# The scan loop of a two-layer hybrid block in another order: decay products behind the transposes, scores as their own item, squares at the end

## The chip, the cores and the metric

The kernel runs on one core of one Trainium2 chip, as one launch. The metric is the time on the device in microseconds; lower is better. The core's engines are TensorE (PE, with its weight loads PEld), VectorE (DVE), ScalarE (ACT), GpSimd (POOL) and SyncE (SP), which here only issues DMAs.

## The reference

One sequence of 1024 tokens of width 1024 goes through two layers in fp32. The first has three mixers side by side (a windowed attention, a state space mixer SSD and a gated delta rule GDN), an output projection, and a gated FFN; the second a full attention and a gated MLP. The change touches the part of the first layer where SSD's recurrence and the windowed attention are computed, chunk by chunk. Cut to that:

```python
# SSD, per chunk: a_cs = cumsum(dt * a); xc = xs * dt
lmat = lower_exp_diff(a_cs)                                   # exp(a_cs[i] - a_cs[j]), lower triangle
scores = einsum('bclhn,bcshn->bhcls', cc, bc) * lmat
y_diag = einsum('bhcls,bcshp->bclhp', scores, xc)
decay_states = exp(a_cs[..., -1:] - a_cs)
chunk_states = einsum('bclhn,bhcl,bclhp->bchpn', bc, decay_states, xc)
# scan over chunks: state * chunk_decay + new; y_off from the state before
y = (y_diag + y_off) + xs * d_skip
g = y * silu(z);  g = g * rsqrt(mean(g * g over a group of 256) + EPS) * norm_w
# windowed attention, per chunk of queries
s = q k^T / 8 - slope * dist;  p = softmax([s, sink])[..., :band];  o = p @ v
# GDN solves a unit lower triangular system per chunk and head (inverse by 32 x 32 blocks)
```

## The kernel before

The host program writes one list of items, `schedule(units)`; every engine's program walks this list in order and issues its own part of each item, so the list fixes each engine's queue. An engine that has no part in an item skips it. Semaphores do the rest: `side_product` waits for a product of PE in one of four PSUM banks that are given out in the list's order, and `side_consumed` for its being read; PE's `bank` waits until the product four places earlier has been read. The attention's scores go to two banks of the `gemm` group.

Tokens are worked on in NT = 8 tiles of 128 ("chunks"). Ahead of the loop all projections are made, and GDN's "pa", "rk", "rj". Then comes the loop over c with these items:

- "sa" c: PE makes the decay's exponents of chunk c in two products of four heads (bc0, bc1; L1576, L1582). ACT takes eight exponentials into E (L2058) and copies their last columns to ed (L2063). POOL makes xc, first xs times dts (L1301), then, once ed is there, xc times ed (L1303). E and xc have two buffers each, so chunk c+2's wait for the readers of chunk c.
- "sg" c: PE multiplies the group factors (L1588), DVE multiplies them into E (L2716, L2717).
- "yd" c: PE multiplies E and xc (L1650), DVE adds the product to mixs (L2782), and this also releases POOL's part of "st".
- "st" c: PE makes the chunk's state (L1653), DVE adds it to Sst (L2785). POOL multiplies xs by dskip (L1306), waits for yd's product to be read, adds mixs (L1308) and multiplies by the gate zs (L1310), which is the event `gated`. ACT waits for `gated` and takes two sums of squares (L2069). POOL also issues one DMA at this item, of a sum of FFN weights that is used much later.
- "yo" c: PE multiplies the state before (L1644); DVE scales the product into mixs and scales the state (L2777, L2778).
- "as" c: PE makes the attention's scores (L1539, L1544), DVE the row maxima amx and their negative anm (L2676 to L2679), ACT four exponentials with sums and one of the sink (L2031, L2036).
- "ap" c: PE transposes the probabilities (L1552), ACT copies them (L2041, L2043), DVE makes 1/sum (L2682, L2683). "ao" c: PE multiplies by v (L1565), DVE scales the result (L2689).
- "inv" n: one of 31 steps of the inverse of all 32 x 32 blocks at once, two DVE operations (L2726, L2728) on (31-n)(n+1) elements; the last one is followed by a copy. Its result goes to DRAM and back through SP, and "gx" (ACT expands it into X and XT) starts the next stage.

SP loads zs for chunk c once chunk c-2 is gated, and the next stage's weights behind the loop.

Of the kernel before, what the change touches and what calls it, by code (L numbers as in the profile page):

```python
# [19 lines left out]
ALU = mybir.AluOpType  # L20
# [5 lines left out]
NT = T // P  # L26
# [166 lines left out]
def schedule(units):  # L193

    by = {u["kind"]: n for n, u in enumerate(units)}
    s, late, begun = [], [], set()
# [30 lines left out]
    steps = iter(range(31))  # L227
    s += [("sa", 0), ("as", 0), ("sg", 0), ("sa", 1), ("yo", 0)]
    for c in range(NT):
        more = c + 1 < NT  # L230
        if more:
            s += [("yd", c), ("ap", c), ("st", c), ("sg", c + 1), ("as", c + 1), ("ao", c), ("yo", c + 1)]
            s += [("sa", c + 2)] * (c + 2 < NT) + [("inv", n) for n in islice(steps, (5, 5, 5, 5, 5, 6, 0)[c])]
        else:
            s += [("gi", 0), ("gx", 0), ("yd", c), ("ap", c), ("ly", (0, 5)), ("gx", 1), ("st", c), ("lx", (0, 5)), ("ao", c)]
            s += [("ly", (0, 6)), ("ly", (1, 5)), ("lx", (0, 6)), ("lx", (1, 5)), ("uw", 0), ("gx", 2)]
# [106 lines left out]
def build_program(nc, a, out):  # L343
# [7 lines left out]
    prod, n = {}, 0  # L351
# [6 lines left out]
    for it in sched:  # L358
        kind, j = it
# [40 lines left out]
    for x, it in enumerate(sched):  # L400
        kind, j = it
# [7 lines left out]
        elif kind == "tk":  # L409
            n = unit_of[j[0], j[1:3]]  # L410
# [4 lines left out]
    for it in sched:  # L415
        kind, j = it
# [104 lines left out]
    with ctx:  # L521
# [67 lines left out]
        amx = sbuf("amx", [4], 221.5)  # L589
        anm = sbuf("anm", [4], 221.5625)  # L590
# [605 lines left out]
        def _(pool):  # L1196


            step = Steps(pool, N["pool_step"])
# [44 lines left out]
            for it in sched:  # L1244
# [32 lines left out]
                elif kind == "pa":  # L1277
# [16 lines left out]
                    step(gp.tensor_tensor(h64(kb[z][:]), h64(qkv[:, c, 256:512]), widen(beta[:, c, :], 64), ALU.mult), "rec_kb")  # L1294
                elif kind == "sa":
                    c, z = j, j % 2
# [33 lines left out]
        def _(pe):  # L1330
# [128 lines left out]
            for it in sched:  # L1459
# [61 lines left out]
                elif kind in ("convT", "zT", "avT", "v2T", "viT", "q2T"):  # L1521
# [8 lines left out]
                    transposed(it, lambda h, src=src: [src[:, (4 * h + i) * P:(4 * h + i + 1) * P] for i in range(4)])  # L1530
                elif kind == "as":
                    if j == 0:
# [227 lines left out]
        def _(act):  # L1760
# [161 lines left out]
            for it in sched:  # L1922
# [128 lines left out]
                elif kind == "sa":  # L2051
# [11 lines left out]
                    step(af(ed[:, c, 0:8], E[z][:, :, P - 1], ACT.Copy), "ed_ready")  # L2063
                elif kind == "st":
                    c, z = j, j % 2
# [178 lines left out]
        def _(dve):  # L2244
# [250 lines left out]
            for it in sched:  # L2495
# [178 lines left out]
                elif kind == "as":  # L2674
                    gemm_product(dve, it)
                    step(v.reduce_max(amx[:], gemm_bank(it).rearrange("p (i n) -> p i n", i=4), axis=AX))  # L2676
                    step(v.scalar_tensor_tensor(out=amx[:], in0=amx[:], scalar=0.125, in1=sinkb[:], op0=ALU.mult, op1=ALU.max))
                    step(v.tensor_scalar(anm[:], amx[:], -1.0, None, ALU.mult))
                    step(v.tensor_tensor(ads[:], sinkb[:], amx[:], ALU.subtract), "att_max")  # L2679
# [225 lines left out]
```

## Time and profile before

| | |
|---|---|
| time, median of 3 runs | 2184.69 us (2183.87 to 2184.88) |
| time of the profiled execution | 2183.6 us |
| its span | 2181.5 us |
| busy share of the span | PE 95%, DVE 59%, ACT 44%, POOL 46% |
| granted TensorE clock, mean | 0.982 of full speed |
| the loop over the eight chunks | about 360 to 480 us of the span |

The span is the profiled execution from its first to its last instruction; the 2.1 us between it and the execution's own time lie around it. All places in time are microseconds from the span's start. A share of the whole says little about a loop of 5% of the span; the loop is read by itself.

### The profile page before, as it was taken

What the parts mean: (1) busy time and instruction counts of PE and PEld (TensorE: products, weight loads), DVE (VectorE), ACT (ScalarE), POOL (GpSimd) and SP (SyncE); (2) the same over time, 40 slices, a digit from 0 to 9 for tenths busy, and PEclk for the clock granted to TensorE, in tenths of its full rate; (3) what the DMA queues carried; (4) which work ended last, traced back from release to release, by engine and by line L of the source; (5) the groups of instructions that cost most, each with busy time, mean ns of one, the idle gap of its engine ahead of it and who ended that gap; (6) DMA issues with size and microseconds to landing.
All of it is one profiled execution on the core that took longest, in us unless ns stands there. A gap on an engine that the chain in (4) does not pass through costs nothing. (4 is left out here: it accounts for less than half of the span.)

```text
span 2181.5 us, 30041 instructions
## 1 busy us (share of the span) xinstructions
PE 2082.7 (95%) x10677; PEld 1755.5 (80%) x10685; DVE 1289.4 (59%) x1872; ACT 955.8 (44%) x1693; POOL 992.9 (46%) x723
## 2 busy tenths in 40 slices
PE   8999999889998999999999998989999999999997
PEld 7888877778786788888888877779998888887886
DVE  4443604867447743434469797789998864225522
ACT  4332215566224434343445655258884444443011
POOL 2333434444246688888850212210003469884344
PEclk9999998999999999999999999999999999999999
DMA  5233412363612122222245424210001112323331
GB/s 165 76 98 112 141 58 47 64 133 54 160 58 87 30 59 68 78 68 78 68 155 145 151 82 145 98 30 1 2 1 44 30 39 57 105 91 107 106 126 77
DMA packets 185892, 179.49 MB, mean 82 GB/s; under 512 B 27556, under 2 KB 147088, under 8 KB 184336
## 3 DMA queue, kind: packets, MB, share of 16 engines
q1 hardware_dynamic: 157568, 107.51, 17.1%
q10 hardware_dynamic: 19216, 46.99, 5.8%
q0 software_dynamic: 8960, 23.07, 4.8%
q8 instruction: 86, 1.41, 0.3%
q14 instruction: 62, 0.51, 0.1%
HBM read 150.81 MB, written 49.81 MB: 92 GB/s over the span
## 5 line engine op out<-in xcount | busy, mean ns | idle before, releaser
L1222 POOL TENSOR_SCALAR w_hi<-w_raw 128x1024 fp32r<-128x1024 f32 x67 | 76.5, 1141 | 467.9 <-issue 313.6
L1364 PE MATMUL gemm<-h_hi,w_hi 128*128 128x512 f32 x688 | 272.8, 396 | 4.5 <-POOL h_lo L1276 4.5
L1366 PE MATMUL gemm<-h_hi,w_lo 128*128 128x512 f32 x688 | 269.1, 391 | 0.0
L1365 PE MATMUL gemm<-h_lo,w_hi 128*128 128x512 f32 x688 | 269.0, 391 | 0.0
L968 POOL TENSOR_TENSOR w_lo<-wsum,w_hi 128x512 fp32r<-128x512 f32 x160 | 214.6, 1341 | 100.4 <-ACT w_hi L1841 92.4
L1841 ACT ACTIVATE w_hi<-wsum 128x512 fp32r<-128x512 f32 x171 | 108.5, 634 | 183.5 <-POOL wsum L959 95.0
L968 POOL TENSOR_TENSOR w_lo<-w_raw,w_hi 128x512 fp32r<-128x512 f32 x86 | 117.7, 1368 | 137.7 <-ACT w_hi L1841 133.1
L1225 POOL TENSOR_TENSOR w_lo<-w_raw,w_hi 128x1024 fp32r<-128x1024 f32 x67 | 166.1, 2480 | 5.6
L1446 PE MATMUL gemm<-h_hi,w_hi 128*128 128x512 f32 x416 | 161.9, 389 | 0.0
L1447 PE MATMUL gemm<-h_lo,w_hi 128*128 128x512 f32 x416 | 161.8, 389 | 0.0
L1448 PE MATMUL gemm<-h_hi,w_lo 128*128 128x512 f32 x416 | 161.8, 389 | 0.0
L1364 PEld LDWEIGHTS gemm<-h_hi,w_hi 128*128 128x128 f32 x688 | 129.9, 189 | 33.9 <-issue 8.2
L1366 PEld LDWEIGHTS gemm<-h_hi,w_lo 128*128 128x128 f32 x688 | 129.9, 189 | 27.5
L1365 PEld LDWEIGHTS gemm<-h_lo,w_hi 128*128 128x128 f32 x688 | 130.0, 189 | 25.5
L959 POOL TENSOR_TENSOR wsum<-w_raw,w_raw 128x512 f32<-128x512 f32 x96 | 129.4, 1348 | 7.5
L1271 POOL TENSOR_TENSOR wt<-h_lo 128x512 f32<-128x512 f32 x12 | 18.9, 1576 | 212.8 <-DVE aoT L2851 208.0
L2304 DVE SCALAR_TENSOR_TENSOR cacc<-cin,cols,cacc 128x1024 f32<-128x1024 f32 x42 | 65.6, 1561 | 84.1 <-ACT cacc L1800 83.1
L2370 DVE TENSOR_TENSOR ca<-m,gemm 128x512 f32<-128x512 f32 x32 | 22.0, 688 | 146.8 <-ACT m L1909 146.7
L1841 ACT ACTIVATE w_hi<-w_raw 128x512 fp32r<-128x512 f32 x130 | 82.4, 634 | 48.2 <-PE gemm L1448 36.0
L1446 PE MATMUL gemm<-cmb,w_hi 128*128 128x512 f32 x240 | 94.0, 392 | 2.9 <-POOL w_lo L968 2.9
L1448 PE MATMUL gemm<-cmb,w_lo 128*128 128x512 f32 x240 | 94.1, 392 | 0.0
L1447 PE MATMUL gemm<-cmb,w_hi 128*128 128x512 f32 x240 | 94.0, 392 | 0.0
(494 smaller groups left out, 5371.2 us busy)
## 6 DMA issues: line engine op xcount, KB each, us to landing
w_raw<-in_w_in SPq DMA_DIRECT2D x60, 512.0 KB, 4.0
down_sums<-in_ffn_w_down POOLq DMA_DIRECT2D x24, 768.0 KB, 7.2
w_raw<-in_ffn_w_gate SPq DMA_DIRECT2D x22, 512.0 KB, 4.1
w_raw<-in_ffn_w_up SPq DMA_DIRECT2D x22, 512.0 KB, 4.1
w_raw<-down_sums SPq DMA_DIRECT2D x44, 256.0 KB, 2.7
w_raw<-in_ffn_w_down SPq DMA_DIRECT2D x44, 256.0 KB, 2.9
w_raw<-in_w_out SPq DMA_DIRECT2D x16, 512.0 KB, 3.7
sig_spill<-quad ACTq DMA_DIRECT2D x5, 1024.0 KB, 3.9
```

The costliest lines, as they stand in the source:

```text
L959: step(ops.tensor_tensor(wsum[sum_of[n]["buf"]][:], x, y, op), "w_sum" if who == "pool" else "w_sum_v")
L968: ops.tensor_tensor(quarter(wlo, slot), x, quarter(whi, slot), ALU.subtract).then_inc(w_split, 1)
L1222: gp.tensor_scalar(hi[:], raw[key % 4][:], 1.0, 0.0, ALU.mult, ALU.add).then_inc(pool_hi, 1)
L1225: gp.tensor_tensor(lo[:], raw[key % 4][:], hi[:], ALU.subtract).then_inc(w_split, 1)
L1364: mm(o, hi[:, k, m], act[0][:, k, t], start=k == 0, stop=False)
L1365: mm(o, hi[:, k, m], act[1][:, k, t], start=False, stop=False)
L1366: last = mm(o, lo[:, k, m], act[0][:, k, t], start=False, stop=k == kt - 1)
L1446: mm(o, hi[:, k, :], b[0], start=k == 0, stop=False)
L1447: mm(o, hi[:, k, :], b[1], start=False, stop=False)
L1448: last = mm(o, lo[:, k, :], b[0], start=False, stop=k == 3)
L1841: step(af(quarter(whi, slot), x, ACT.Copy), "w_quarter_hi")
L2304: step(v.scalar_tensor_tensor(out=buf[:], in0=cin[:, i:i + T], scalar=cols[:, wcol:wcol + 1], in1=buf[:], op0=ALU.mult, op1=ALU.add), "con ...
```

## The change

- "sa" now holds only PE's decay products and ACT's exponentials. POOL's part is an item of its own, "sx".
- "as" now holds only DVE's and ACT's part. PE's score products are an item of their own, "ax"; the key of their banks stays ("as", c).
- ACT's squares leave "st" and become the item "sq" at the end of a step.
- A step's order was yd, ap, st, sg, as, ao, yo, sa, inv, and becomes yd, ap, sa, inv, sg, ax, as, st, sx, ao, yo, sq. In it sa, sx are for chunk c+2, and sg, ax, as, yo for c+1. Five (once six) inverse steps stand at inv in steps 0 to 5.
- anm, the negated maximum, is made by -2 amx + amx in place of a multiplication by -1.

```diff
-    s += [("sa", 0), ("as", 0), ("sg", 0), ("sa", 1), ("yo", 0)]
+    s += [("sa", 0), ("sx", 0), ("ax", 0), ("as", 0), ("sg", 0), ("sa", 1), ("sx", 1), ("yo", 0)]
     for c in range(NT):
         more = c + 1 < NT
         if more:
-            s += [("yd", c), ("ap", c), ("st", c), ("sg", c + 1), ("as", c + 1), ("ao", c), ("yo", c + 1)]
-            s += [("sa", c + 2)] * (c + 2 < NT) + [("inv", n) for n in islice(steps, (5, 5, 5, 5, 5, 6, 0)[c])]
+            s += [("yd", c), ("ap", c)] + [("sa", c + 2)] * (c + 2 < NT) + [("inv", n) for n in islice(steps, (5, 5, 5, 5, 5, 6, 0)[c])]
+            s += [("sg", c + 1), ("ax", c + 1), ("as", c + 1), ("st", c)] + [("sx", c + 2)] * (c + 2 < NT)
+            s += [("ao", c), ("yo", c + 1), ("sq", c)]
         else:
-            s += [("gi", 0), ("gx", 0), ("yd", c), ("ap", c), ("ly", (0, 5)), ("gx", 1), ("st", c), ("lx", (0, 5)), ("ao", c)]
+            s += [("gi", 0), ("gx", 0), ("yd", c), ("ap", c), ("ly", (0, 5)), ("gx", 1), ("st", c), ("sq", c), ("lx", (0, 5)), ("ao", c)]
...
-                elif kind == "sa":
+                elif kind == "sx":
                     c, z = j, j % 2
                     if c == 0:
                         side_consumed(pool, (("rj", NT - 1), "kq1"))
...
-                elif kind == "as":
+                elif kind == "ax":
+                    it = ("as", j)
                     if j == 0:
                         for kd in (("aq", 0), ("aq", 1), ("ak", 0)):
                             gemm_consumed(pe, unit_of[kd])
...
-                elif kind == "st":
+                elif kind == "sq":
                     c, z = j, j % 2
                     act.wait_ge(N["gated"], c + 1)
...
-                    step(v.tensor_scalar(anm[:], amx[:], -1.0, None, ALU.mult))
+                    step(v.scalar_tensor_tensor(out=anm[:], in0=amx[:], scalar=-2.0, in1=amx[:], op0=ALU.mult, op1=ALU.add))
```

## Rows read from the trace of the kernel before

**Rows 1.** The page: the span, and PE's busy time (share) and instructions.

```profile
span 2181.5 us, 30041 instructions
PE 2082.7 (95%) x10677; PEld 1755.5 (80%) x10685; DVE 1289.4 (59%) x1872; ACT 955.8 (44%) x1693; POOL 992.9 (46%) x723
```

**Rows 2.** Timeline of PE, "yd" products: start, length, engine, line, operation [idle before].

```profile
368.25 1.97 PE L1650 MATMUL side<-xc,E 128*128 128x64 f32 x16 [0.66 <-DVE E L2717]
...
384.22 1.90 PE L1650 MATMUL side<-xc,E 128*128 128x64 f32 x16
...
452.17 1.90 PE L1650 MATMUL side<-xc,E 128*128 128x64 f32 x16
...
466.68 1.89 PE L1650 MATMUL side<-xc,E 128*128 128x64 f32 x16
```

**Rows 3.** Who waited for whom in 360 to 480: us in total, times, longest.

```profile
POOL xc L1303 <- ACT ed L2063: 48.0, 8, 7.0
ACT mixs L2069 <- POOL xs L1310: 40.6, 8, 5.7
```

**Rows 4.** Timeline of 395 to 425, ACT and POOL in one period.

```profile
401.65 1.04 POOL L1303 TENSOR_TENSOR xc<-xc,ed 128x512 f32<-128x512 f32 x1 [6.23 <-ACT ed L2063]
...
403.92 1.56 POOL L1306 TENSOR_TENSOR xs<-xs,dskip 128x512 f32<-128x512 f32 x1
...
405.56 1.26 POOL L1308 TENSOR_TENSOR xs<-xs,mixs 128x512 f32<-128x512 f32 x1
...
406.90 1.27 POOL L1310 TENSOR_TENSOR xs<-xs,zs 128x512 f32<-128x512 f32 x1
...
408.26 0.42 ACT L2069 ACTIVATE mixs<-xs 128x256 f32<-128x256 f32 x1 [5.50 <-POOL xs L1310]
...
412.23 3.17 ACT L2058 ACTIVATE E<-side,nacs 128x128 f32<-128x128 f32 x8
```

**Rows 5.** Timeline of PE, one period from "sa" to "yo".

```profile
382.01 0.38 PE L1576 MATMUL side<-negb,identb 128*128 128x512 bf16 x1
...
385.96 1.04 PE L1552 MATMUL side<-con,asb 128*128 128x128 f32 x8
387.39 1.13 PE L1653 MATMUL side<-xc,Bt 128*128 128x256 f32 x4 [0.39 <-ACT E L2058]
388.73 0.71 PE L1588 MATMUL side<-BC 128*128 128x128 f32 x4 [0.20 <-DVE mixs L2782]
389.49 1.03 PE L1544 MATMUL gemm<-akT,aqT 128*128 128x256 f32 x4
...
393.16 1.08 PE L1644 MATMUL side<-Sst,BC 128*128 128x256 f32 x4
```

**Rows 6.** DVE: the inverse's line (ns min/median/max, first and last start), one maximum.

```profile
L2726 DVE TENSOR_TENSOR w_raw<-AB,w_raw x31: 191/357/427, 385.1 to 455.6; 128x31 f32<-128x31 f32 x2, 128x60 f32<-128x60 f32 x2, 128x87 f32<-128x87 f32 x2, 128x112 f32<-128x112 f32 x2
...
419.86 1.22 DVE L2676 TENSOR_REDUCE amx<-gemm 128x4 f32<-128x1024 f32 x1 [0.45 <-PE gemm L1544]
```

**Rows 7.** POOL and DVE beside each other: two timelines, then two lines' durations.

```profile
408.25 1.04 POOL L1301 TENSOR_TENSOR xc<-xs,dts 128x512 f32<-128x512 f32 x1
...
408.28 1.03 DVE L2678 TENSOR_SCALAR anm<-amx 128x4 f32<-128x4 f32 x1
...
687.22 10.44 POOL L1276 TENSOR_TENSOR h_lo<-hfull,h_hi 128x512 fp32r<-128x512 f32 x7
...
692.02 4.50 DVE L2525 TENSOR_TENSOR m<-hfull 128x512 f32<-128x512 f32 x3
...
L2678 DVE TENSOR_SCALAR anm<-amx x8: 170/170/1149, 366.3 to 465.8; 128x4 f32<-128x4 f32 x8
...
L2525 DVE TENSOR_TENSOR m<-hfull x6: 691/1531/2771, 692.0 to 706.2; 128x512 f32<-128x512 f32 x6
```

**Rows 8.** PE by stretch (busy, granted clock, DMA), and the scores there.

```profile
374.00:376.00 2.00, 2.00 (x8) 0.50 0.00 0
...
376.54 1.90 PE L1544 MATMUL gemm<-akT,aqT 128*128 128x256 f32 x4 [0.22 <-issue]
```

## The prediction

> **What bounds the kernel now.** I read the page first: PE is busy for 95% of 2181.5 us, DVE for 59% [rows 1]. The change touches one stage only, the loop over eight chunks in which SSD's scan, the window attention and the 31 steps of the inverse share the engines; so what counts is whether this loop gets shorter, not the total of any engine. The loop's clock is PE's "yd" product (L1650): its first one starts at 368.25, the second at 384.22, the seventh at 452.17, the eighth at 466.68 [rows 2]. That is 98.4 us for seven steps, 14.1 each. The chain of waits in this stretch has two big ones: POOL waits 48.0 us for ACT's "ed", ACT waits 40.6 us for POOL's gated rows [rows 3]. They are two sides of one ring. Read in order of time it closes: the decay's exponentials (3.17, then "ed") release POOL's second factor at 401.65 (1.04), behind it stand the issue of a DMA, dskip (1.56), the sum with mixs (1.26) and the product with zs (1.27); only then do ACT's squares start, 5.50 us idle before them, and behind the squares in ACT's queue stand the attention's exponentials and, at 412.23, the next decay's exponentials [rows 4]. From squares to squares 14.1 us. PE waits little: its items in one period, from "sa" (382.01) to the end of "yo" (393.16 + 1.08), take 12.2 us, the wait of 0.39 ahead of "st" and one of 0.20 ahead of "sg" among them [rows 5]. So PE isn't far behind. Without these waits and the overlap of its last items I count 11.1 us of issue per chunk. DVE's own chain is the other thing to see, since the change leaves it alone in length but not in place.
>
> **The change, part by part.** Moved on PE: the two decay products from behind "yo" to behind the transposes. Moved on ACT: their eight exponentials, now ahead of the attention's; the squares, now behind them. This opens the ring: POOL gets "ed" a whole item ahead of the squares, and ACT no longer waits for POOL. POOL's queue keeps its order (products xc of chunk c+2 still stand behind st(c)), and so does SP's: neither gets or loses a DMA. Moved on DVE: the inverse's block of ten operations from the end of the step to ahead of the decay's factors, and the state's sum behind the maximum. Moved on PE: "st" from ahead of the scores to behind them. PE's matmuls are the same in number.
>
> What is the new ring? DVE. One step of it, in its queue's order, each operation with 0.04 between: the yd sum 0.73, aden and its reciprocal 0.42, the inverse 3.9 to 4.5, two factor products 1.44, the maximum 1.26 with three tiny operations 0.6, the state's sum 0.72, two attention products 0.65, "yo" and the scaling of the state 1.45. The big operations take 0.69 [rows 7] and the maximum 1.22 [rows 6]. The inverse: its 31 steps have (31-j)(j+1) elements twice, 191 ns at 31 elements and 427 at 256 [rows 6], so about 160 ns and 1.04 ns an element, with 0.035 between: 2.85 us for steps 0 to 4 (and 1.0 of memsets), 3.9 for 5 to 9, 4.5 for 10 to 14 and 15 to 19, 4.1 for 20 to 24, 3.5 for the last six and, by the same slope, 1.1 for the copy of 1024 elements behind them. To this comes what DVE waits for PE: yo can only start when DVE has added the state (0.1 + 1.08, of which DVE's attention products hide 0.65), and yd takes 1.90 behind it [rows 2, 5], of which DVE's yo pair hides all but 0.1: 0.65 us. Sum with 4.5 of inverse: 12.2 us. That would be 1.9 below today's 14.1.
>
> **The collision.** In the kernel before, the inverse runs while POOL sits in its 6.23 us of idle time [rows 4]. Afterwards it follows the yd sum directly, and that sum is just what releases POOL's two longest elementwise operations. The trace shows what happens when the two meet: a DVE operation on 128x4 that takes 170 ns alone takes 1.03 us when it is issued 0.03 after a POOL operation of 1.04, and ends with it; and in the stretch 687 to 697 POOL's seven operations come every 1.49 us and DVE's three, 691 ns alone, every 1.50 [rows 7]. So DVE operations whose inputs both lie in SBUF go one to each POOL operation. Operations that read PSUM don't wait: the maximum at 419.86 takes 1.22 with POOL's 1.26 on top of it [rows 4, 6]. For the new place I go by this alternation. The first inverse operation waits for the mixs sum (loses 0.83 us), the second for the zs product (1.1): 1.9 us a chunk, which is the gain. Period without more of it: 13.8 with a block of 3.9, 14.4 with 4.5.
>
> The Trainium skill, "SBUF — State Buffer", section "Who interferes with whom", puts it harder: the pair of ports that DVE and GpSimd share is an exclusive lock held for the whole instruction, and the loser fully blocks. By that no DVE operation would slip into POOL's start-up, each meeting would cost DVE POOL's full 1.27 and 0.08, and the forecast would lie about 4 us higher. The rows show a pair taking 1.49 us, not the 1.96 of 1.27 + 0.69, so I keep 1.9.
>
> POOL's other three operations: xc(c+2) waits for PE's st(c), which now comes 8.7 us after yd starts (1.9 yd, 1.1 transposes, 2.5 decay products with the wait for the yd sum on their second bank, 0.7 sg, 2.0 scores, 0.9 to 1.1 st; from [rows 5]). DVE's block starts 3.2 after yd and ends at 3.2 + 1.9 + 3.9 to 4.5 = 9.0 to 9.6. So the first xc product meets the last inverse operation of a long block (0.9 us), and the DMA issue puts dskip (1.56) at 12.4 to 14.0 after yd, where DVE's three tiny operations lie at 11.4 to 13.7; where one is caught it costs 0.9 to 1.5, and the attention's exponentials, the state's sum, yo and the next yd wait with it. Going through all steps in order of time in this way I get, for the distance from yd to yd: step 0 17.8 (before 15.97: memsets and inverse steps meet POOL's xc, dskip, sum and product there, factors start at 380.0 where PE has been ready since 378.6, and the maximum's tail meets both xc), step 1 13.8, steps 2 and 3 16.0 each (both collisions), step 4 13.9 (none), step 5 15.7 (one), step 6 9.45. Step 6 has no inverse, no decay product and no ring: it is 14.5 before (452.17 to 466.68). Before, steps 1 to 5 are 452.17 - 384.22 = 67.95 us; after, 75.4. Sum: +1.8 + 7.45 - 5.05 = +4.2 us.
>
> **The rest.** The squares of chunk 6 now stand between the attention's exponentials and the expansion of X: 1.24 us later on the chain, of which 0.75 is made good since these exponentials end 1.35 after yd instead of 2.12: +0.5. The second form of anm (two SBUF inputs, in place of one) costs nothing: the form before takes 170 ns alone and was itself held up to 1149 [rows 7]; 128x4 elements leave no more than the fixed part in either form, so 0, at worst 0.1 in each of eight steps (+0.8, kept in the range), at best 0. The inverse is done earlier relative to the loop's end, but its readers didn't wait for it before. Everything behind the loop starts from its results, so its shift is kept to the end. Last the TensorE clock: where PE had waited for ACT between its transposes it was granted 0.50 (1.2 GHz of 2.4) at 374 to 376, and the scores at 376.54 took 1.90, against 1.03 in the next step [rows 5, 8]. Afterwards PE waits up to 4 us in one piece, ahead of yo, in each long period. Bounds: nothing, or yo +1.0 and yd up to +1.9 in all five periods, less the collision of xc that later PE avoids, +12. Since most of PE's items lie under DVE's block I take +1.5. Forecast: 4.2 + 0.5 + 1.5 = +6.2 us. The profiled execution took 2183.6 (span 2181.5 and 2.1 around it), the median is 2184.69; on the median 2190.9.
>
> **Rivals.**
> - *The lock bites once a step only* (+1.9, no later collision; POOL's operations fall into DVE's PSUM operations). For it: step 4 comes out so, and 0.2 us decide. Periods 13.8, 14.4, 14.4, 13.9, 14.1, so yd number eight at 466.1: -0.1 with the squares, 2184.6. No change.
> - *The other side: DVE's block is not held up.* If POOL's sum and product came late, or the inverse's broadcast reads didn't contend, DVE's ring is 11.7 to 12.3 a step and step 0 is 16.3: 384.5 + 60.4 + 9.1 = 454.0, 12.7 earlier, -12.2: 2172.5. It decides as soon as the block and the tiny operations lose less than 0.9 us a step together (then the sum is below -4.4). Against it: rows 7, and that the yd sum releases both at once. Half of it would give -4 to -6.
> - *The clock*: +4.7 + 12 = about 2201. For it the idle time in one piece; against it that DVE's block hides all but yo and yd.
> - *The change does nothing* since PE is the bound: against it PE's 12.2 us beside 14.1. It would give 2184.7 too, and its chance is counted with the first.
>
> **How the numbers follow.** About 0.2% (4.4 us) is what a measurement of this kernel can tell from no change. Forecast 0.45, of which 0.08 falls below +4.4; one bite 0.25; other side 0.18; clock 0.12. Slower 0.37 + 0.12 = 0.49, same 0.33, faster 0.18. The range 2180 to 2198 holds the forecast, the one bite, the mild part of the other side and half of the clock's. The forecast's own range is 2186 to 2196.
>
> **What would show it.** ACT's wait for POOL's xs gone (40.6 us), POOL's wait for ed gone; instead POOL waits for PE's st or DVE's yd sum, PE waits for DVE ahead of yo. The first two operations of each inverse block take about 1.2 us instead of 0.3 to 0.4: if they don't, I am wrong by 10 us and more. yd to yd: 14 to 16 in steps 1 to 5, under 10 in step 6. Wrong in size: if the tiny operations escape dskip, or PE's clock is at 0.5 for most of the loop.

## The result, and the profile after

The changed kernel takes 2199.24 us (median of 6 runs, 2198.5 to 2203.87) beside 2183.8 us before (6 runs, 2180.89 to 2184.88): a ratio of 1.0076, 95% interval 1.0066 to 1.0086. It is 15.4 us slower. The forecast was 6.2 slower; the sign came out, the time lies outside the range of 2180 to 2198. The page [rows 1]:

```profile
span 2196.7 us, 30049 instructions
PE 2088.8 (95%) x10685; PEld 1766.2 (80%) x10685; DVE 1303.3 (59%) x1872; ACT 954.8 (43%) x1693; POOL 992.0 (45%) x723
```

PE's recorded busy time is up by 6 us for the same matmuls, DVE's by 14 us. Where that lies, the loop's clock tells. Timeline of PE, "yd" products (now L1652), all eight [rows 2]:

```profile
368.14 1.97 PE L1652 MATMUL side<-xc,E 128*128 128x64 f32 x16 [0.65 <-DVE E L2719]
...
387.20 3.52 PE L1652 MATMUL side<-xc,E 128*128 128x64 f32 x16
...
403.63 1.89 PE L1652 MATMUL side<-xc,E 128*128 128x64 f32 x16
...
420.37 3.51 PE L1652 MATMUL side<-xc,E 128*128 128x64 f32 x16
...
439.50 3.52 PE L1652 MATMUL side<-xc,E 128*128 128x64 f32 x16
...
455.78 2.75 PE L1652 MATMUL side<-xc,E 128*128 128x64 f32 x16
...
472.06 1.89 PE L1652 MATMUL side<-xc,E 128*128 128x64 f32 x16
...
481.16 1.89 PE L1652 MATMUL side<-xc,E 128*128 128x64 f32 x16
```

Seven steps take 481.16 - 368.14 = 113.0 us, 14.6 more than before. Behind the eighth yd the two kernels run alike: 2196.7 - 481.2 = 1715.5 us beside 1714.8. So nearly all of the loss is made in this loop. Step by step, from yd to yd:

| step | 0 | 1 | 2 | 3 | 4 | 5 | 6 | sum |
|---|---|---|---|---|---|---|---|---|
| before | 15.97 | 12.08 | 15.12 | 13.03 | 15.07 | 12.65 | 14.51 | 98.4 |
| predicted | 17.8 | 13.8 | 16.0 | 16.0 | 13.9 | 15.7 | 9.45 | 102.65 |
| after | 19.06 | 16.43 | 16.74 | 19.13 | 16.28 | 16.28 | 9.10 | 113.0 |

The same rows carry the second message: yd is the same sixteen matmuls each time, and it took 1.89 or 3.51 us. Four of the eight are slow in whole or in part. The waits of 360 to 480 (us in total, times, longest) [rows 3]:

```profile
ACT asb L2033 <- DVE ads L2681: 36.3, 8, 6.7
POOL xs L1309 <- DVE mixs L2784: 27.4, 6, 7.6
POOL xc L1302 <- PE side L1655: 25.3, 6, 5.6
...
PE side L1646 <- DVE Sst L2787: 16.5, 6, 4.7
```

The old ring is open: ACT's wait of 40.6 us for POOL's gated rows is gone, and POOL's wait for "ed" is down from 48.0 us to 9.5, in two places. All the waits at the top now end at DVE, or at PE's "st", as forecast; PE itself waits for DVE's Sst ahead of "yo".

One period with PE cold at its end, DVE first: the inverse's block (L2728, L2730) and the operations behind it [rows 6, 7].

```profile
403.93 0.69 DVE L2779 TENSOR_TENSOR mixs<-side,eacs 128x512 f32<-128x512 f32 x1 [0.73 <-PE side L1646]
...
405.63 0.69 DVE L2784 TENSOR_TENSOR mixs<-mixs,side 128x512 f32<-128x512 f32 x1 [0.28 <-PE side L1652]
...
406.76 1.22 DVE L2728 TENSOR_TENSOR w_raw<-AB,w_raw 128x231 f32<-128x231 f32 x1
408.02 1.34 DVE L2730 TENSOR_TENSOR w_raw<-w_raw,w_raw 128x231 f32<-128x231 f32 x1
409.40 0.41 DVE L2728 TENSOR_TENSOR w_raw<-AB,w_raw 128x240 f32<-128x240 f32 x1
...
412.56 1.15 DVE L2730 TENSOR_TENSOR w_raw<-w_raw,w_raw 128x255 f32<-128x255 f32 x1
...
416.44 0.83 DVE L2679 SCALAR_TENSOR_TENSOR amx<-amx,sinkb 128x4 f32<-128x4 f32 x1
...
420.71 0.69 DVE L2779 TENSOR_TENSOR mixs<-side,eacs 128x512 f32<-128x512 f32 x1 [1.68 <-PE side L1646]
...
423.99 0.69 DVE L2784 TENSOR_TENSOR mixs<-mixs,side 128x512 f32<-128x512 f32 x1 [1.86 <-PE side L1652]
```

And POOL over the same time [rows 4]:

```profile
406.46 1.26 POOL L1309 TENSOR_TENSOR xs<-xs,mixs 128x512 f32<-128x512 f32 x1 [1.87 <-DVE mixs L2784]
407.81 1.30 POOL L1311 TENSOR_TENSOR xs<-xs,zs 128x512 f32<-128x512 f32 x1
412.24 1.18 POOL L1302 TENSOR_TENSOR xc<-xs,dts 128x512 f32<-128x512 f32 x1 [3.13 <-PE side L1655]
...
414.97 1.19 POOL L1239 DMA_DIRECT2D down_sums<-in_ffn_w_down  x1 [0.37 <-POOL xc L1304]
415.74 1.50 POOL L1307 TENSOR_TENSOR xs<-xs,dskip 128x512 f32<-128x512 f32 x1
```

Read the two side by side. DVE's first inverse operation starts 0.30 behind POOL's sum and takes 1.22 us, its second 1.34; their neighbours of the same size take 0.41. The last of the block takes 1.15 beside POOL's xc, and amx (L2679), 0.16 alone, takes 0.83 beside dskip. Over the whole inverse its two lines show it (busy us, mean ns) [rows 6]:

```profile
L2730 DVE TENSOR_TENSOR w_raw<-w_raw,w_raw 128x31 f32<-128x31 f32 (+15 forms) x31 | 18.0, 581 | 1.1
L2728 DVE TENSOR_TENSOR w_raw<-AB,w_raw 128x31 f32<-128x31 f32 (+15 forms) x31 | 18.0, 579 | 1.1
```

36.0 us, where the same 62 operations took 10.7 + 10.6 = 21.3 before: 14.7 us more of DVE in the chain; 2.1 of them are the hold at 374.53, told next. The two operations end 0.26 and 0.25 us behind the ends of POOL's (407.72, 409.11), so all but about 0.15 of their own 0.41 lies behind POOL's work. The Trainium skill's "SBUF — State Buffer", section "Who interferes with whom", has the later one blocked fully. They start 0.30 and 0.21 behind POOL's, so by that rule they would have taken 0.96 + 0.41 = 1.37 and 1.09 + 0.41 = 1.50 us; the rows, with 1.22 and 1.34, agree but for 0.15. The two SBUF inputs of the forecast's rule are not the limit, though: its own first row, anm in its old form, has one such input (amx) and was held in the kernel before.

A third kind of hold stands where POOL issues its DMA. DVE, then POOL, in step 3:

```profile
434.32 2.27 DVE L2680 SCALAR_TENSOR_TENSOR anm<-amx 128x4 f32<-128x4 f32 x1
...
434.21 1.28 POOL L1239 DMA_DIRECT2D down_sums<-in_ffn_w_down  x1 [0.42 <-POOL xc L1304]
435.02 1.55 POOL L1307 TENSOR_TENSOR xs<-xs,dskip 128x512 f32<-128x512 f32 x1
```

anm takes 0.16 us alone (it is the median of its eight). Here it starts 0.11 behind the start of the issue and ends at 436.59, where dskip ends (436.57): 2.1 us lost in one operation of four elements a row. In step 0 an inverse operation is caught the same way (374.53, 2.38 us), 2.1 more than its size asks for.

PE and the granted clock. PE's row where it waited, then three stretches of 15 us (length, then busy us and count of PE, PEld, DVE, ACT, POOL; PE's clock; share and GB/s of DMA) [rows 5, 8]:

```profile
418.53 2.04 PE L1646 MATMUL side<-Sst,BC 128*128 128x256 f32 x4 [4.71 <-DVE Sst L2787]
...
385.00:400.00 15.00, 14.64 (x71) 13.54 (x72) 10.85 (x21) 7.21 (x22) 4.47 (x5) 0.66 0.41 72
400.00:415.00 15.00, 12.35 (x91) 11.46 (x90) 13.26 (x24) 7.83 (x24) 8.98 (x9) 1.00 0.40 71
415.00:430.00 15.00, 11.47 (x58) 10.66 (x59) 10.88 (x20) 7.42 (x23) 4.83 (x4) 0.66 0.28 53
```

PE stood idle for 4.71 us in one piece, and behind it, from 418 to 423, the granted clock was 0.50 (1.2 GHz of 2.4): yo took 2.04 instead of 1.10, yd 3.51 instead of 1.89. DVE waits 1.68 for the one and 1.86 for the other (rows 420.71 and 423.99 above), against 0.73 and 0.28 in the warm step in front (403.93 and 405.63). That is 0.95 + 1.58 = 2.5 us in the ring where both are cold. In the whole loop DVE's waits for yo exceed 0.73 three times (0.92, 0.95, 0.95) and those for yd 0.28 four times (1.61, 1.58, 1.58, 0.87): 8.5 us. The mean clock over the span is down from 0.982 to 0.978.

### The profile page after: what moved, and what is told of

The parts are those of the page before. It is cut to its first block and busy times, and to the rows that moved or that the text cites. A ratio compares the mean times of both kernels' runs of the same rounds, so it can differ in the third digit from the quotient of the medians.

```text
span 2196.7 us, 30049 instructions
## 1 busy us (share of the span) xinstructions
PE 2088.8 (95%) x10685; PEld 1766.2 (80%) x10685; DVE 1303.3 (59%) x1872; ACT 954.8 (43%) x1693; POOL 992.0 (45%) x723
```

## The experiments

In every row the ratio is to the kernel before, run on the same chip. "Loop" is the distance from the first yd to the eighth in the profiled run (98.4 before, 113.0 after). For scale, 0.1% is 2.2 us. What lies behind the loop took 1712 (e6) to 1719 us (e11) in the profiled runs, e14 and e15 aside, so small differences are read from the loop. e2 and e8 leave part of the work out: they are prices, not versions.

| run | edit | time, us | ratio (95%) | loop |
|---|---|---|---|---|
| e1_fill | after, 14 small PE products ahead of yo | 2199.32 | 1.0062 (1.0043 to 1.0081) | 111.4 |
| e2_small | after, POOL's sum and product on 8 columns | 2187.84 | 1.0016 (1.0006 to 1.0025) | 103.6 |
| e3_inv_end | after, inverse back at the step's end | 2197.3 | 1.006 (1.0045 to 1.0075) | 113.3 |
| e4_sq_end | before, squares at the end | 2180.99 | 0.9986 (0.9976 to 0.9995) | 92.5 |
| e5_inv_only | before, inverse behind the transposes | 2210.66 | 1.0122 (1.0107 to 1.0137) | 123.1 |
| e6_st_only | before, st and squares behind the scores | 2189.54 | 1.0027 (1.0017 to 1.0036) | 104.5 |
| e7_sa_early | e4, decay products behind the transposes | 2195.07 | 1.0051 (1.0032 to 1.007) | 109.0 |
| e8_small_fill | e2 and a fill of 10 products | 2178.97 | 0.9976 (0.9967 to 0.9985) | 93.0 |
| e9_fill10 | after, fill of 10 | 2201.62 | 1.008 (1.0065 to 1.0095) | 113.9 |
| e10_dskip | before, dskip into POOL's wait for ed | 2178.72 | 0.9974 (0.9964 to 0.9985) | 90.2 |
| e11_sq_dskip | e4 and e10 together | 2178.14 | 0.9973 (0.9961 to 0.9984) | 90.8 |
| e12_late_fill | e9, POOL's sum waits for the factors | 2192.13 | 1.0038 (1.0023 to 1.0053) | 106.5 |
| e13_fill18 | after, fill of 6, then 18 | 2197.32 | 1.0059 (1.0046 to 1.0071) | 112.6 |
| e14_no_dma | after, POOL's DMA issues behind the loop | 2247.18 | 1.0296 (1.0283 to 1.0309) | 117.1 |
| e15_best | e10, POOL's DMA issues behind the loop | 2224.79 | 1.0186 (1.0173 to 1.0199) | 89.0 |

**The clock and the collision, each and together.** e1 puts work on PE where it waits, so that the clock has no idle piece to fall in. The results of these products are read by nobody, and one takes 0.24 us.

```diff
+                        if 0 < c < 7:
+                            for _ in range(14):
+                                mm(b[:, 0:P], ident, ident, start=True, stop=True)
                         if c > 0:
                             side_consumed(pe, (("st", c - 1), 0))
```

> The changed kernel with 14 small products of PE (128x128, identity by identity, overwritten later) ahead of its wait for the state in each yo of chunks 1 to 6, so that PE isn't idle there. Nothing else changes. Theory 'clock': what the changed kernel loses beyond my sum is TensorE at half speed after its wait ahead of yo, where yo takes 2.04 and yd 3.5 us (1.10 and 1.89 otherwise) in three steps and yd 2.75 in a fourth; with PE busy yo and yd are short in all of them, the eight yd starts span about 104 instead of 113 us and the time falls by 6 to 9 us, to about 2191. Rival 'order alone': the time of yo and yd isn't on the path, the span of the starts stays at 113 and the time at 2199, or rises by the fill's own 2 us a step.

The clock was granted at 1.00 from 385 to 460 and yd took 1.89 in these steps; they were 15.81, 15.79, 15.99, 15.86 and 16.75 us, 80.2 in all, 4.7 less than after. The whole time did not follow: the clock fell once more later (a yd of 3.51 at 467.49, step 6 12.16 instead of 9.10), so the loop won 1.6 us; behind it the profiled run was 3.4 longer (1718.9 against 1715.5), and the time won nothing. Part of what the clock gave back went into new meetings: with DVE's queue at other moments the DMA issue now catches amx in three steps (2.11 us at 398.86, 2.04 at 446.56, 2.11 at 463.02), where after has one hold of over 2 us in these steps. Summed over the seven steps, DVE's waits for yo and yd fell from 15.2 to 9.2 us, and what its operations took beyond their own length rose from 20.2 to 23.2. As a price of the whole clock term it is inconclusive.

e2 leaves POOL's sum with mixs and its product with zs undone but for 8 of 512 columns, so the two operations that hold up the inverse become short:

```diff
-                    step(gp.tensor_tensor(xs[:, c, :], xs[:, c, :], mixs[z][:], ALU.add))
+                    step(gp.tensor_tensor(xs[:, c, 0:8], xs[:, c, 0:8], mixs[z][:, 0:8], ALU.add))
...
-                    step(gp.tensor_tensor(xs[:, c, :], xs[:, c, :], zs[z][:], ALU.mult), "gated")
+                    step(gp.tensor_tensor(xs[:, c, 0:8], xs[:, c, 0:8], zs[z][:, 0:8], ALU.mult), "gated")
```

> The changed kernel, with POOL's sum with mixs and product with zs done on 8 of 512 columns (this leaves out 504 columns of both, so y and its gate are incomplete). Order and waits are the same, two POOL operations of 1.26 us become short. Theory 'collision': these two hold up the first two inverse operations of each block (1.1 to 1.3 us each instead of 0.2 to 0.4), so each of steps 0 to 5 is 1.9 to 2.2 us shorter, the yd starts span about 101, the time is 2186 to 2190. Rival 'position': DVE would lose the time anyway, waiting for PE's sg product or scores: under 3 us gained.

2187.84 us, 11.4 less than after, 9.4 of it in the loop. PE's clock still fell in three steps (yd 3.51 at 386.16 and 458.42, 3.52 at 428.22), though PE's waits ahead of yo were now 1.5 to 1.9 us:

```profile
426.38 2.04 PE L1646 MATMUL side<-Sst,BC 128*128 128x256 f32 x4 [1.86 <-DVE Sst L2787]
428.22 3.52 PE L1652 MATMUL side<-xc,E 128*128 128x64 f32 x16
```

So the clock falls in this order of items without the collision and without the long wait of 4.7 us too. The step between the yd of 401.36 and that of 414.34 took 12.98 us, with the clock at 1.00 and 0.3 us of holds: about 12.7 for DVE's ring by itself, with an inverse block of 4.5.

e8 has e2's edit and a fill as in e1, of 10 products in chunks 1 to 5.

> The changed kernel with both cuts together: POOL's sum and product on 8 of 512 columns (the rest left out), and 10 small products of PE ahead of yo in chunks 1 to 5. If collision and clock are two separate costs, what they gained one by one on the yd starts (9.4 us, and 4.7 in steps 1 to 5) nearly adds up: starts 99 to 101 apart against 103.6 with the small POOL operations alone, 2182 to 2185. If the fill only shifts the wait, 103 to 104 and 2187 to 2188.

Both cuts together: 2178.97, 20.3 us below after and 5.7 below the kernel before beside it. With the small operations in place the fill is worth 8.9 us (10.6 in the loop); on the changed kernel it gave 0 in e1. The two gains don't add. The inverse of e8, DVE, and the granted clock of two stretches:

```profile
403.55 0.44 DVE L2731 TENSOR_TENSOR w_raw<-AB,w_raw 128x231 f32<-128x231 f32 x1
404.02 0.40 DVE L2733 TENSOR_TENSOR w_raw<-w_raw,w_raw 128x231 f32<-128x231 f32 x1
...
400.00:415.00 15.00, 15.00 (x117) 14.30 (x115) 12.28 (x26) 9.53 (x32) 5.56 (x7) 1.00 0.49 81
415.00:430.00 15.00, 15.00 (x118) 14.32 (x118) 12.65 (x29) 8.97 (x28) 5.37 (x8) 1.00 0.43 78
```

The same two operations as above, 0.44 and 0.40 instead of 1.22 and 1.34. PE is busy for 15.00 of 15 us here, because of the fill: the steps of 13.2 us are PE's, and DVE's ring by itself is less.

e9 is the fill of e8 on the kernel after, to make the pair complete.

> The changed kernel with 10 small products of PE ahead of yo in chunks 1 to 5 (the fill of the last run, with POOL's operations whole). The first fill, 14 products in chunks 1 to 6, cost step 6 about 3 us by itself (12.2 instead of 9.1). Theory 'clock': steps 1 to 5 at 15.8 as with the first fill and step 6 near 9 to 9.5, so the starts span 106 to 109 and the time is 2191 to 2195. Rival 'the clock costs nothing': 113 and 2199.

It was too short. The fill took 2.45 us. Where PE then waited 2.37 and 2.42 more the clock fell (yd 3.51 at 401.75, 2.82 at 450.57), where it waited 2.54 it stayed (433.97), and in chunk 6, which has no fill, it fell behind a wait of 5.45 (468.97): loop 113.9, time 2201.62, nothing won. e13 takes 18 products in chunks 2 to 6, and 6 in chunk 1:

```diff
-                            for _ in range(14):
+                            for _ in range(18 if c > 1 else 6):
```

> The changed kernel with PE's fill made long enough: 6 small products ahead of yo in chunk 1, 18 in chunks 2 to 6 (about 0.24 us each, so 4.3 us; the fills of 14 and of 10 left waits of 1.5 to 2.5 us, and in some steps the clock still fell). Theory 'clock costs what the waits for yo and yd show': all yd at 1.9, steps 1 to 5 at 15.8 and step 6 at 9.2, starts 106 to 108 apart against 113.0, time 2192 to 2195. Rival 'what the clock takes would be lost otherwise': starts at 110 and more, 2197 and more.

The time missed it again (2197.32, loop 112.6), and by its numbers the rival fits better. But steps 0 and 1 came out at 20.76 and 18.64 (19.06 and 16.43 in after) for reasons beside the clock, which was low around the yd between them in both kernels. In step 0 a DMA issue catches amx for 2.28 us (0.53 in after). In step 1 the 18 products ran too long: they end at 406.06, while DVE had the state ready at 403.48, and DVE then waits 3.10 us for yo in place of 0.73. From 400 to 475 the treatment held, and this is the cleanest view of the ring with the collisions and without the clock. The fill of step 1, then a later step on PE, a stretch, and the hold that takes its place on DVE:

```profile
401.99 4.24 PE L1645 MATMUL side<-con 128*128 128x128 f32 x36
...
437.72 1.13 PE L1649 MATMUL side<-Sst,BC 128*128 128x256 f32 x4 [0.76 <-DVE Sst L2790]
...
430.00:445.00 15.00, 14.24 (x113) 13.55 (x112) 13.35 (x23) 6.94 (x22) 7.29 (x6) 1.00 0.37 62
450.37 2.04 DVE L2682 SCALAR_TENSOR_TENSOR amx<-amx,sinkb 128x4 f32<-128x4 f32 x1
```

PE still waits 0.76 for DVE, so DVE sets the step: 15.77, 15.99, 15.85 us in steps 2 to 4, as in e1, 47.6 together against 52.2 in after. Each is 2.6 us and more above e8's 13.2. Three times, as in e1, amx is held for over 2 us by an issue (2.28, 2.04, 2.11): with DVE's queue at other moments the meetings shifted, and these ate part of the gain.

**Where POOL and DVE meet.** e12 keeps all of POOL's work and moves only its place: the sum with mixs waits until DVE has read sg(c+1), which is behind the inverse. It has e9's fill.

```diff
                     side_consumed(pool, (("yd", c), 0))
+                    if c + 1 < NT:
+                        side_consumed(pool, (("sg", c + 1), 0))
                     step(gp.tensor_tensor(xs[:, c, :], xs[:, c, :], mixs[z][:], ALU.add))
```

> The changed kernel with the fill of 10 and one more wait: POOL starts the sum with mixs only when DVE has read the sg product of c+1, behind the inverse's block, so that all its work is done but beside DVE's PSUM operations. Theory 'where they meet decides': the block's 1.9 us a step are won, the tiny operations and the scaling of the state lose about 1 of it to zs and xc: 2 to 5 us below the run with the fill alone. Rival 'number of POOL operations decides, not their place': no change against it.

9.5 us below e9 (7.4 in the loop), more than expected. The inverse's two lines are back to 12.8 and 11.5 us. So the place of the meeting counts, with POOL's work the same. What is left is another meeting; DVE, then POOL:

```profile
415.37 2.65 DVE L2785 TENSOR_TENSOR Sst<-Sst,cd 128x512 f32<-128x512 f32 x1
...
415.19 1.19 POOL L1239 DMA_DIRECT2D down_sums<-in_ffn_w_down  x1 [0.37 <-POOL xc L1304]
415.95 1.50 POOL L1307 TENSOR_TENSOR xs<-xs,dskip 128x512 f32<-128x512 f32 x1
```

The scaling of the state (0.69 alone) starts 0.18 behind the start of the DMA issue and takes 2.65 us. It is the hold of anm again, on another operation, and it comes in four steps (2.80, 2.65, 2.79, 2.74): 8.2 us of DVE beyond their own length.

**The DMA issue.** So e14 takes the eight issues out of the loop, to the next stage:

```diff
-for kind in ("st", "r1")])
+for kind in ("r2", "r1")])
```

> The changed kernel with POOL's eight DMA issues of the loop moved behind it, to the items r2 of the next stage (the same transfers, later). In the changed kernel's rows two DVE operations that were issued during such an issue ended only with the dskip behind it (2.38 us in step 0, 2.27 in step 3). Theory 'the issue belongs to the collision': POOL's dskip comes 1.3 us earlier, beside DVE's state sum or ahead of the tiny operations, the two long holds go: 2 to 5 us below 2199. Rival: only the places shuffle, within 2 us.

48 us slower than after, for a reason that was not on my list. The waits of 500 to 620:

```profile
POOL down_sums L1239 <- issue: 61.0, 11, 6.7
```

Eleven issues of this queue that stand close together wait up to 6.7 us each. POOL's kbv products stand among them, PE waits 15.5 us for these in two pieces, and is busy for 23.98 of 40 us in 580 to 620 where it had 40.00 before:

```profile
580.00:620.00 40.00, 23.98 (x116) 20.07 (x116) 10.25 (x26) 7.31 (x17) 10.67 (x13) 0.76 0.60 93
```

For the holds the run is clean, though: with no issue in the loop the longest of the held operations is one of the inverse with 1.37 us, and amx takes 1.05 at most. No operation of DVE was held for over 2 us here. The loop was no shorter all the same (117.1): every yd but the first and the last took 2.7 to 3.5 us, and why PE's clock fell in each step here stays open. So what the holds by the issue cost in the loop can't be read from this run.

**The parts of the change, on the kernel before.** Squares to the end of the step:

```diff
-            s += [("sa", c + 2)] * (c + 2 < NT) + [("inv", n) for n in islice(steps, (5, 5, 5, 5, 5, 6, 0)[c])]
+            s += [("sa", c + 2)] * (c + 2 < NT) + [("sq", c)] + [("inv", n) for n in islice(steps, (5, 5, 5, 5, 5, 6, 0)[c])]
```

> The kernel before with one part of the change: ACT's squares at the end of the step, behind the decay's exponentials and ahead of the inverse; the rest in its old order. Theory 'ring': before, ed waits behind the squares and these for POOL; opened, steps take 12.5 to 14 instead of 14.1 and step 6 12 instead of 14.5: 4 to 8 us faster than before, the yd starts span 91 to 95. Rival 'DVE bounds both': no change within 2 us.

2180.99 us, 4.0 better than its own before. DVE is now busy for up to 14.00 of 15 us:

```profile
400.00:415.00 15.00, 13.21 (x90) 11.53 (x91) 14.00 (x29) 9.83 (x30) 8.80 (x8) 1.00 0.38 71
```

Only the inverse moved, as the order of a step:

```diff
-yd ap st sq sg ax as ao yo sa sx inv
+yd ap inv st sq sg ax as ao yo sa sx
```

> The kernel before with one part of the change: only the inverse's steps moved, from the end of the step to behind the transposes; everything else in the old order, squares still in st. Theory 'collision': POOL's xc, dskip, sum and product all start at this place (ed comes just ahead of the transposes), each takes about 1 us from the block, so steps 0 to 5 get 1.5 to 3 us longer: the yd starts span 106 to 112 instead of 98.4, the time is 2192 to 2198. Rival 'the inverse's place alone is harmless' (the run with the inverse put back was within 2 us of the changed kernel): 2184 to 2187.

+26 us, twice what was expected. The waits of 360 to 495:

```profile
POOL xc L1302 <- ACT ed L2063: 75.3, 8, 12.4
ACT mixs L2069 <- POOL xs L1309: 38.8, 7, 5.7
PE side L1644 <- DVE Sst L2785: 23.1, 6, 5.6
```

Here the old ring is still closed, and the held-up inverse stands in it: POOL's sum and product delay the inverse, the inverse the state's sum and yo, they the next decay, and this POOL's next xc. Both costs are paid, and a third: in each of the six blocks one operation of the inverse meets POOL's DMA issue and takes 2.15 to 2.38 us.

Only st and the squares moved:

```diff
-yd ap st sq sg ax as ao yo sa sx inv
+yd ap sg ax as st sq ao yo sa sx inv
```

> The kernel before with one part of the change: only the state's product and sum moved behind the scores and the maximum (squares with them, in ACT's order behind the attention's exponentials). POOL's xc of c+2 then waits for the later state, ed still comes at the end of the step. Theory: off the ring's long side, since POOL's first xc is hidden in its wait for ed: the time within 3 us of before. Rival: PE or POOL waits for the late state, 5 us and more slower.

+4.8 us on the median of 2184.7 beside it, between the expectations. DVE waits 9.2 us for yo in its loop, which stands behind the late state. Then e4 with the decay's products and exponentials early:

```diff
-yd ap st sg ax as ao yo sa sx sq inv
+yd ap sa st sx sg ax as ao yo sq inv
```

> The run with the squares at the end (2181.0, starts 92.5 us apart) with one more part of the change: the decay's products and exponentials behind the transposes, the inverse left at the end. PE's second decay bank waits until DVE has read the yd product, DVE reads it only behind the inverse's block, and st and sg stand behind in PE's queue: theory 'PE behind DVE' says DVE waits about 2 us a step for st, as it waited 17.4 us for sg in the run with the inverse put back: starts 103 to 108 apart, 2191 to 2197. Rival 'the early decay is good or neutral': 2178 to 2183.

2195.07, 14 above e4, as expected. This part, which opens the ring, costs by itself. In its loop POOL waits 45.8 us for the yd sum and DVE 20.6 us for PE's "st" (7 times, up to 6.7), which stands behind the decay's products.

Last, the other way round: only the inverse put back to the end of the step, in the new order.

```diff
-yd ap sa inv sg ax as st sx ao yo sq
+yd ap sa sg ax as st sx ao yo sq inv
```

> The changed kernel with only the inverse's steps put back to the end of a step, behind yo and the squares. Theory 'place of the inverse': the collision with the sum and product goes (1.9 a step), but DVE then waits about 1.7 for PE's sg product, since PE's second decay bank waits for the yd sum behind the inverse, and dskip falls into the block: about 16.5 a step, 106 to 110 over the starts, so 3 to 6 us faster than the changed kernel. Rival 'the moved decay products and scores are what costs': within 2 us of the changed kernel. If it comes back to the time before, the inverse's place is all of it.

2197.3, 2 us below after and not 3 to 6; the loop, 113.3, is no shorter, and the two intervals overlap. The waits of 360 to 480:

```profile
POOL xs L1310 <- DVE mixs L2785: 37.0, 6, 6.8
...
DVE E L2719 <- PE side L1591: 17.4, 6, 7.0
```

The inverse's operations are no longer held, and in place of that DVE waits up to 7.0 us at a time for PE's group factors (L1591). These stand behind the decay's products, whose second bank waits for the yd sum, and that now stands behind the inverse. Where the inverse is put, it delays something: the factors' inputs here, itself there.

**A better version.** In the kernel before POOL idles 6 us for "ed" while dskip (1.5 us) stands behind it in the ring. e10 makes the dskip product of the chunk before right behind the first xc product, in that idle time:

```diff
+                    if c > 0:
+                        step(gp.tensor_tensor(h64(xs[:, c - 1, :]), h64(xs[:, c - 1, :]), widen(dskip[:], 64), ALU.mult))
...
-                    step(gp.tensor_tensor(h64(xs[:, c, :]), h64(xs[:, c, :]), widen(dskip[:], 64), ALU.mult))
+                    if c == NT - 1:
+                        step(gp.tensor_tensor(h64(xs[:, c, :]), h64(xs[:, c, :]), widen(dskip[:], 64), ALU.mult))
```

> The kernel before with one POOL operation moved: the product of xs with dskip for chunk c is made right behind xc's first product of c+1 or c+2's predecessor, that is one item earlier, in POOL's idle wait for ed, for chunks 0 to 6; the order of items is untouched. Theory 'ring': the ring ed, xc, dskip, sum, product, squares, exponentials, ed gets 1.6 us shorter, less what dskip now takes from the inverse (about 1): steps 13.0 to 13.6 instead of 14.1, 3 to 7 us faster than before. Rival 'DVE bounds the old order as well': no change.

e11 is the same edit on e4.

> The run with the squares at the end (2181.0, ratio 0.9986) with the same move of dskip. There DVE is busy 13.5 of 15 us and POOL's ring is open, so by 'DVE bounds' the move only trades one collision (tiny operations with the zs product) for another (inverse with dskip): within 2 us of 2181. By 'ring', 3 us and more below it.

2178.72 and 2178.14 us: 5 us faster than before, 20.5 to 21 faster than after, and the two are equal. DVE has little room left; its busy time in e10:

```profile
400.00:415.00 15.00, 13.32 (x90) 11.56 (x91) 14.01 (x28) 9.15 (x27) 8.54 (x8) 1.00 0.39 71
```

e15 has e10's and e14's edits.

> The kernel before with dskip one item earlier in POOL's queue (2178.7, ratio 0.9974) and the loop's eight DMA issues moved behind the loop too. Theory 'DVE bounds what is left': its steps are 12.2 to 13.4 of which DVE is busy 13.5 in 15, so 0 to 2 us more than the run with dskip alone, 2177 to 2179. Rival 'the ring still bounds': the issue's 1.3 us a step come back in full, 2170 to 2173.

89.0 in the loop, 1.2 better than e10 in all seven steps, as DVE's bound would have it and not 1.3 a step. Behind the loop it takes 1765.5 us beside e10's 1715.1, with 75.2 us of waits at fourteen issues of the same queue as in e14: 2224.79.

## Why the prediction was right in sign and wrong in size

- **The ring.** Right: ACT's wait for POOL went, POOL's wait for ed nearly so, and DVE's chain sets the step. Its length without collisions was put at 12.2 with a block of 4.5, though its terms add up to 12.4 (and the periods of 13.8 and 14.4 go by that). One step of e2 shows about 12.7: DVE waits 0.73 + 0.28 = 1.01 us for PE where the sum had 0.65.
- **The collision.** Right, and its size nearly so. The first two operations of the block were forecast at about 1.2 us and a loss of 1.9 together; they took 1.22 and 1.34 where 0.41 is due, 1.7. The inverse's lines grew by 14.7 us over six steps. The tiny operations as a whole lost nothing new: amx, anm and ads take 4.6 + 3.4 + 2.0 = 10.0 us beside 3.3 + 3.2 + 3.7 = 10.2 before. What I had wrong here is the DMA issue, taken as no more than what shifts dskip; it holds DVE longer than any elementwise operation, 2.1 us lost at 374.53 and at 434.32.
- **The clock: this is the step that failed.** The mechanism stood in the forecast, the size was wrong. Its two bounds were nothing and 12 us, and of these I took 1.5, "since most of PE's items lie under DVE's block". Most of them do, but yo and yd don't: they stand directly behind the wait that makes the clock fall, and DVE waits for each. Measured by those waits the term is 8.5 us, nearly six times what was taken. (Removed by a fill it was worth 8.9 us of time with the collision away, e8 against e2; with the collision in place e1 got 4.7 back in steps 1 to 5 and nothing in the time.) Put into the sum: +4.2 for the loop as forecast, +8.5 in place of 1.5, makes 12.7; the loop grew by 14.6, so 1.9 us are left for everything else in seven steps (+0.3 in step 0, +1.9 in steps 1 to 5 where 84.9 - 75.4 = 9.5 and 7.5 of it is clock, -0.35 in step 6, which took 9.10 and not 9.45). In steps 1 to 5 the 0.36 a step by which the waits for PE were put too low would make 1.8 by itself. The two holds by a DMA issue, 2.1 us each, weren't in the sum either; how they and the holds that were forecast balance, step by step, I can't split further.
- **The two together.** I priced them as separate terms. Collision away: 11.4 us. Fill alone: nothing, since it failed in some step each time and moved the meetings in the others. Both: 20.3 us. The same fill of 10 covers PE's wait where DVE's block isn't held up (e8, the clock at 1.00 from 385 to 460) and leaves 2.4 us of it where it is (e9). It would be tempting to tell one chain, the collision lengthens PE's wait and so the clock falls; but e2 has no such collision, waits of 1.5 to 1.9 us, and three slow yd as well. That the clock's term could be had back alone, with the collisions in place, no run shows.
- **The squares** of chunk 6 (+0.5) can't be seen apart; what lies behind the eighth yd is 0.7 longer, in the noise. The other form of anm cost nothing (0.16 us alone, 0.17 before).
- **The rivals.** "The lock bites once" and "not held up" fell with the rows of the inverse. The one named "the clock", about 2201 at a chance of 0.12, was nearest (2199.2), and it should have had more: the forecast itself named the wait ahead of yo as one of up to 4 us in one piece, with yo and yd right behind it.
- **Parts against the whole.** On the kernel before the parts cost -4 (squares), +26 (inverse), +5 (st) and, above the squares, +14 (decay early); that adds up to 41, and together they cost 15. A sum of parts would have misled; by the waits above, a part by itself leaves or makes another ring.

Left open: why the clock was low through all of e14's loop, and why it fell behind some waits of 1.5 to 2.5 us and not behind others.

## What to carry to other kernels

Before an operation with two SBUF inputs is moved on DVE, ask what POOL does at the new place, and above all whether the operation ahead of it in DVE's queue is what releases POOL. When another engine's work makes PE wait in one piece, look at what stands right behind that wait, and price it at half clock as well as at full. A ring that is opened helps only down to the next engine's busy time: here DVE had 14.0 of 15 us, and moving one POOL operation of 1.5 us into idle time brought as much as any new order. An issue of a DMA from POOL is to be placed like a computing operation: away from DVE's short ones, and away from the next issue.

## What the runs showed of the hardware that had not been expected

- A DVE operation with two SBUF inputs that started 0.11 to 0.74 us behind the start of a DMA issue on POOL (1.2 to 1.3 us long) was held by the issue and by the dskip product behind it, in all 30 such meetings of these loops: 2.27 us for one that takes 0.16, 2.65 for one of 0.69, 2.38 for an inverse operation of 0.25. It ended behind dskip by its own length less 0.12 to 0.14 us (0.02 for 0.16, 0.12 for 0.25, 0.57 for 0.69); behind POOL's sum and product, at 407.98 and 409.36, it was its own length less 0.15. One that had started 0.05 to 0.17 before the issue kept its own length.
- Issues of POOL's DMA queue that follow each other closely waited up to 6.7 us each (61.0 us for eleven) in e14; spread over the loop's steps they start 0.4 us behind the operation in front and take 1.2 to 1.3.
- A fill of PE need not cover the whole wait. In e1 the clock stayed at 1.00 with 1.45 to 1.66 us of idle time left behind the fill in four steps, and fell with 2.19; in e9 it fell with 2.37 and 2.42 and stayed with 2.54. A fill that is too long delays yo itself: 2.6 us in step 1 of e13.
